# Second MLP product in seven block products

**Trace summary.** One profiled execution on the slowest core, in us unless ns is written; L12 is line 12 of the kernel. 1 busy time (PEld: TensorE's weight loads), 2 busy tenths in 40 slices (PEclk: granted clock), 3 DMA queues, 4 the chain that ended last, 5 costly groups with the idle time before them and its releaser, 6 DMA issues.

```text
span 2634.9 us, 40651 instructions; the slowest of 8 cores (2597.3 to 2634.9 us)
## 1 busy us (share of the span) xinstructions
PE 2572.3 (98%) x12952; PEld 1224.0 (46%) x12952; DVE 1380.3 (52%) x2261; ACT 1070.9 (41%) x1808; POOL 817.2 (31%) x1021
## 2 busy tenths in 40 slices
PE   5899999999999999999999999999999999999998
PEld 2544444444454444444445444444445444445443
DVE  4753446745647334665456633565335753357334
ACT  2432236434434324543434423643543433364323
POOL 5034342543302323243320322322431033314323
PEclk9988899999999999999999999999999999999999
DMA  9988796567754322247555323214445333302322
GB/s 185 214 152 186 159 204 147 121 136 144 217 164 145 119 104 102 60 117 210 173 212 187 109 89 121 89 53 150 148 146 203 133 118 116 126 31 105 117 90 80
DMA packets 122944, 361.33 MB, mean 137 GB/s; under 512 B 24432, under 2 KB 71536, under 8 KB 105712
## 3 DMA queue, kind: packets, MB, share of 16 engines
q1 hardware_dynamic: 73536, 230.67, 25.7%
q0 software_dynamic: 38112, 55.58, 14.6%
q10 hardware_dynamic: 11088, 72.49, 8.1%
HBM read 326.20 MB, written 88.08 MB: 157 GB/s over the span
## 4 chain that ended last, share of the span: by engine, by line
PE 89%; DMA 5%; DVE 3%; issue 1%; SPq 0%; ACT 0%; ACTq 0%; POOL 0%; DVEq 0%; POOLq 0%
PE bank L939 34%; PE bank L851 26%; PE bank L792 11%; PE bank L778 10%; DMA scr_s<-Z 3%; PE bank L922 3%; PE bank L613 2%; DVE Z L446 2%; PE bank L1062 2%; DMA scr_a<-Z 1%; PE bank L723 1%; DMA Z<-scr_s 1%; PE bank L1305 1%; DMA Z<-scr_a 0%; DMA h<-x 0%
## 5 line engine op out<-in xcount | busy, mean ns | idle before, releaser
L939 PE MATMUL bank<-Z 128*128 128x512 bf16 x4096 | 922.3, 383 | 0.0
L446 POOL TENSOR_TENSOR Z<-Z 128x512 bf16<-128x512 f32 x512 | 531.0, 1051 | 748.8 <-ACT Z L836 399.0
L800 DVE TENSOR_TENSOR h<-bank,h 128x512 f32<-128x512 f32 x640 | 431.1, 688 | 486.0 <-PE bank L939 397.0
L939 PEld LDWEIGHTS bank<-Z 128*128 128x128 bf16 x4096 | 402.1, 99 | 484.7 <-issue 39.6
L446 DVE TENSOR_TENSOR Z<-bank,Z 128x512 f32<-128x512 f32 x336 | 232.2, 692 | 490.3 <-PE bank L851 469.7
L851 PE MATMUL bank<-Z 128*128 128x512 f16 x1792 | 435.0, 383 | 7.4 <-DVE Z L446 7.2
L858 ACT ACTIVATE Z<-bank 128x512 f32<-128x512 f32 x336 | 190.2, 589 | 542.9 <-PE bank L851 540.6
L778 PE MATMUL bank<-xnT,Z 128*128 128x512 f16 x1792 | 397.7, 381 | 3.0 <-DVE xnT L625 3.0
L836 ACT ACTIVATE Z<-Z 128x512 f32<-128x512 f32 x336 | 211.5, 629 | 334.0 <-DVE Z L446 333.8
L851 PE MATMUL bank<-xnT,Z 128*128 128x512 f16 x1344 | 330.5, 382 | 0.0
L851 PEld LDWEIGHTS bank<-Z 128*128 128x128 f16 x1792 | 175.7, 99 | 225.7 <-issue 28.9
(11 more groups left out here) (101 smaller groups left out, 1746.6 us busy)
## 6 DMA issues: line engine op xcount, KB each, us to landing
Z<-wcache SPq DMA_DIRECT2D x66, 1024.0 KB, 5.1
Z<-wcache SPq DMA_DIRECT2D x55, 896.0 KB, 4.6
wcache<-Z ACTq DMA_DIRECT2D x29, 1024.0 KB, 9.3
wcache<-Z SPq DMA_DIRECT2D x28, 896.0 KB, 7.3
Z<-w POOLq DMA_DIRECT2D x48, 512.0 KB, 6.5
Z<-wcache ACTq DMA_DIRECT2D x21, 1024.0 KB, 5.7
h<-x SPq DMA_DIRECT2D x32, 512.0 KB, 10.4
Z<-w POOLq DMA_DIRECT2D x16, 1024.0 KB, 14.9
```

What stands on the lines that cost most here:

```text
L446: P.op(eng, lambda e: e.tensor_tensor(out=out, in0=in0, in1=in1, op=op), reads=reads, writes=writes)
L800: small("dve", lambda e: e.tensor_tensor(out=h[:, tb, d * 512:(d + 1) * 512], in0=banks[b][:], in1=h[:, tb, d * 512:(d + 1) * 512], op=ALU ...
L939: r = e.matmul(banks[b][:], lhsT=lhs(kc, tb), rhs=where[slot].v[:, kc, :], start=start and x_ == 0, stop=stop and x_ == len(ks) - 1)
```

**Timings so far.**

- Times of two runs: 2624.2 and 2868.84 us, median 2746.52 us
- The profiled execution's own time: 2637.51 us
- Its span, slowest core: 2634.9 us (cores: 2597.3 to 2634.9 us)
- Granted TensorE clock, mean of a core: 0.984 to 0.996 of full speed
- TensorE busy: 2572.3 us, 98% of the span, 12952 matmuls
- VectorE busy: 1380.3 us, 52%
- ScalarE busy: 1070.9 us, 41%
- GpSimd busy: 817.2 us, 31%
- HBM read and written: 326.20 and 88.08 MB
- The chain that ended last: TensorE 89%, DMA 5%, VectorE 3% of the span

**Computes.**

```python
h = x
for i in range(2):
    # i = 0: convolution mixers; i = 1: chunked spatial gating
    h = h + mixer_i(rms_norm(h, norm_g[i]))
    a = jax.nn.relu(rms_norm(h, mlp_norm_g[i]) @ mlp_w1[i])   # 1024 -> 4096
    h = h + (a * a) @ mlp_w2[i]                               # 4096 -> 1024
return rms_norm(h, final_norm_g)
```

**Modification.** In passes 2 to 4, quarters 0 to 2 of each MLP compute the second product in blocks too: tokens in two halves (tiles of even and of odd number), hidden features in two, outputs in two, with seven products in place of eight. `hsum` makes the sums of `hid` on VectorE, in place for one of them. `block_second` goes over the tokens in pairs of tiles, first pairs 0 and 1, then 2 and 3; every product is added to `h` from PSUM, and a bank goes on to collect the next product. One addition in seven goes over ScalarE and GpSimd. The weight sums are made in the first pass and stored in `wblk`. The fourth quarter and the first pass keep the form of before (`plain_second`, whose matmuls are the old ones). The halves of the first product are regrouped to the same tiles, `hid` and `w2` become float16, all of `w1_1` is stored in the first pass, and the ring has pages of 1 KB, 46 in an MLP, in which a piece takes a run of pages.

```diff
 NTB = 8
-LOW = 4
-NSLOT = 7
+LOW = 32
+WTOP = 46
+WMIX = 56
...
+    wblk = nc.dram_tensor("wblk", [6, 7, 128, 2048], H16, kind="Internal").ap()
...
-        Xs = at(NSLOT * 8 * KB, 4, 4, 512, dt=H16)
-        hid = nx(8, T, dt=B16)
+        Xs = at(WTOP * KB, 4, 4, 512, dt=H16)
         rbuf = [nx(512) for _ in range(10)]
+        hid = nx(4, 4, 512, dt=H16)
+        Hs = nx(3, 4, 512, dt=H16)
...
+        W2ORDER = ("b11", "t3", "t2", "b21", "t1", "t4", "b22")
+        W2PLACE = {"b11": 0, "b21": 1, "t3": 2, "b22": 3, "t1": 4, "t2": 5, "t4": 6}
...
                 for fq in range(4):
                     for m in range(4):
-                        pieces.append((f"w1_{L}", fq, m))
-                    for d in range(2):
-                        pieces.append((f"w2_{L}", fq * 1024, d * 512))
-        assert len(pieces) == n_mt * NPIECE
+                        pieces.append((_mt, f"w1_{L}", fq, m))
+                    if _mt > 0 and fq < 3:
+                        for nm in W2ORDER:
+                            pieces.append((_mt, f"w2_{L}", fq, nm))
+                    else:
+                        for d in range(2):
+                            pieces.append((_mt, f"w2_{L}", fq * 1024, d * 512))
...
+        def summed(i):
+            return isinstance(pieces[i][3], str)
 
         def plain(i):
-            return blocks(i) and pieces[i][1] == 0 and pieces[i][2] < PLAIN
-
-        def first_mt(i):
-            return 1 if pieces[i][0] == "w1_1" and n_mt > 1 else 0
+            return blocks(i) and pieces[i][2] == 0 and pieces[i][3] < PLAIN
 
         def fresh(i):
-            return i // NPIECE <= first_mt(i)
+            return pieces[i][0] == 0
...
+        def split2(i):
+            return pieces[i][1][:2] == "w2" and not summed(i) and pieces[i][2] < 3072
 
         def store_back(i):
-            return i // NPIECE == first_mt(i) and i + NPIECE < len(pieces)
+            return fresh(i) and n_mt > 1
 
         def size(i):
-            return 2048 if plain(i) else 3584 if blocks(i) else 4096
+            return 2048 if plain(i) or summed(i) else 3584 if blocks(i) else 4096
...
         def place(i):
-            wn, r0, _ = pieces[i]
+            _mt, wn, r0, _ = pieces[i]
+            n = size(i) // 512
             last = wn == "w2_1" and r0 == 3072
...
+            top = LOW if low_only[0] or wn.startswith("ev") or last else WMIX if in_mix1[0] and wn.startswith("od") else WTOP
...
+            def fit(lo, hi):
+                best = None
+                for a_ in range(lo, hi - n + 1):
+                    if any(used_[a_:a_ + n]):
+                        continue
+                    key = (max(freed[a_:a_ + n]), a_)
+                    if best is None or key < best:
+                        best = key
+                return None if best is None else best[1]
+
+            tries = [(LOW, top), (0, LOW)] if blocks(i) else [(0, LOW), (LOW, top)]
+            for lo, hi in tries + [(0, top)]:
+                a_ = fit(lo, min(hi, top))
+                if a_ is not None:
+                    live[i] = (a_, n)
+                    return a_
+            return None
...
                 dst, keys = cached(i)
-                P.op("act" if in_mixer[0] else "sp", lambda e: e.dma_start(out=dst, in_=wcache[i % NPIECE][:, 0:size(i)]),
-                     reads=[("wc", i % NPIECE)], writes=keys, dma=f"v{q}")
+                if summed(i):
+                    src, sk = wblk[int(wn[3]) * 3 + r0][W2PLACE[c0]], ("wk", wn, r0, W2PLACE[c0])
+                else:
+                    n_ = cnum[pieces[i][1:]]
+                    src, sk = wcache[n_][:, 0:size(i)], ("wc", n_)
+                P.op("act" if in_mixer[0] else "sp", lambda e: e.dma_start(out=dst, in_=src),
+                     reads=[sk], writes=keys, dma=f"v{q}")
...
         def xsum(c):
+            ev, od = (slice((2 * c + r) * 128, (2 * c + r + 1) * 128) for r in range(2))
             cs = slice(c * 128, (c + 1) * 128)
-            ct = slice(512 + c * 128, 512 + (c + 1) * 128)
-            a11, a12, a21, a22 = xnT[:, 0:4, ct], xnT[:, 4:8, ct], xnT[:, 0:4, cs], xnT[:, 4:8, cs]
+            a11, a12, a21, a22 = xnT[:, 0:4, od], xnT[:, 4:8, od], xnT[:, 0:4, ev], xnT[:, 4:8, ev]
...
-        def relu_sq(src, rkeys, t_, row, col):
+            r = 1 if nm in ("a11", "a12") else 0
+            return ((lambda kc: xnT[:, 4 * j + kc, :].rearrange("p (q r t) -> p q r t", r=2, t=128)[:, :, r, :]),
+                    [("xnT", 2 * q + r, j) for q in range(4)])
...
+        def relu_sq(src, rkeys, t_, row, k, m):
             small("act", lambda e: e.activation(out=t_.v, in_=src, func=AF.Relu), rkeys, t_.k())
-            tt("pool", hid.v[:, col, row * 512:(row + 1) * 512], t_.v, t_.v, ALU.mult, t_.k(),
-               hid.k(col * T + row * 512, col * T + (row + 1) * 512))
+            tt("pool", hid.v[:, 2 * k + row, m, :], t_.v, t_.v, ALU.mult, t_.k(), hk(2 * k + row, m))
+
+        def relu_sq_half(src, rkeys, t_, s_, k, m):
+            small("act", lambda e: e.activation(out=t_.v, in_=src, func=AF.Relu), rkeys, t_.k())
+            tt("pool", hid.v[:, 2 * k:2 * k + 2, m, s_ * 256:(s_ + 1) * 256].rearrange("p r (q t) -> p q r t", q=2),
+               t_.v.rearrange("p (q r t) -> p q r t", q=2, r=2), t_.v.rearrange("p (q r t) -> p q r t", q=2, r=2), ALU.mult,
+               t_.k(), hk(2 * k, m, s_ * 256, s_ * 256 + 256) + hk(2 * k + 1, m, s_ * 256, s_ * 256 + 256))
...
@@ -939,14 +987,164 @@
                         r = e.matmul(banks[b][:], lhsT=lhs(kc, tb), rhs=where[slot].v[:, kc, :],
...
-                P.op("pe", mm, reads=where[slot].k() + [k for kc in ks for k in hid.k(kc * T + tb * 128, kc * T + tb * 128 + 128)],
+                P.op("pe", mm, reads=where[slot].k() + [k for kc in ks for k in hk(2 * (kc // 4) + tb % 2, kc % 4, tb // 2 * 128, tb // 2 * 128 + 128)],
...
+            def plain_second(fq, prev, post, flush):
+                p2 = [take((f"w2_{L}", fq * 1024, d * 512))[0] for d in range(2)]
...
+                form = split2(p2[0]) and store_back(p2[0])
+                if form:
+                    w_a, w_b = (where[i].v.rearrange("p a b -> p (a b)") for i in p2)
+                    ka, kb = (where[i] for i in p2)
+                    lo, hi = slice(0, 2048), slice(2048, 4096)
...
+                for tb in range(NTB):
...
+                    if form and tb == 1:
+                        P.op("act", lambda e: e.dma_start(out=dst[:, 0:2, :], in_=where[p2[0]].v.rearrange(
+                            "p (b a) n -> p b (a n)", b=2)), reads=ka.k(), writes=wkey(0, 1), dma=f"wq{fq % 2}")
+                        tt("dve", ts[0], w_b[:, lo], w_a[:, lo], ALU.subtract, kb.k(0, 2048) + ka.k(0, 2048), tk[0])
+                    if form and tb == 3:
+                        tt("dve", ts[1], w_b[:, hi], ts[0], ALU.subtract, kb.k(2048, 4096) + tk[0], tk[1])
+                    if form and tb == 5:
+                        tt("dve", ts[2], w_a[:, hi], ts[1], ALU.subtract, ka.k(2048, 4096) + tk[1], tk[2])
+                        P.op("act", lambda e: e.dma_start(out=dst[:, 4:7, :], in_=Hs.v.rearrange("p j a n -> p j (a n)")),
+                             reads=Hs.k(), writes=wkey(4, 5, 6), dma=f"wr{fq % 2}")
+                    post(tb)
+                    if fq < 3 and tb >= 2:
+                        prep_to(min((fq + 1) * 6 + tb - 1, (fq + 1) * 6 + 4))
+                if form:
+                    tt("dve", w_b[:, lo], w_b[:, hi], w_b[:, lo], ALU.subtract, kb.k(), kb.k(0, 2048))
+                    P.op("act", lambda e: e.dma_start(out=dst[:, 2:4, :], in_=where[p2[1]].v.rearrange(
+                        "p (b a) n -> p b (a n)", b=2)), reads=kb.k(), writes=wkey(2, 3), dma=f"ws{fq % 2}")
+                flush()
+                for i in p2:
+                    release(i)
+
...
+            HOP = {"a11": (0, 1), "a12": (1, 1), "a22": (1, 0), "s2": (0, 0)}
+            HSUM = {"s1": 0, "s3": 1, "s4": 2}
+            W2OF = {nm: b_ for nm, (a_, b_) in PROD.items()}
+
+            def hsrc(nm):
+                if nm in HSUM:
+                    j = HSUM[nm]
+                    return (lambda m: Hs.v[:, j, m, :]), (lambda m: Hs.k((j * 4 + m) * 512, (j * 4 + m + 1) * 512))
+                k, r = HOP[nm]
+                return (lambda m: hid.v[:, 2 * k + r, m, :]), (lambda m: hk(2 * k + r, m))
+
+            def hsum(m):
+                (a11, k11), (a12, k12), (a22, k22), (a21, k21) = (
+                    (f(m), k(m)) for f, k in (hsrc(nm) for nm in ("a11", "a12", "a22", "s2")))
+                (s1, k1), (s3, k3), (s4, k4) = ((f(m), k(m)) for f, k in (hsrc(nm) for nm in ("s1", "s3", "s4")))
+                tt("dve", s3, a11, a21, ALU.subtract, k11 + k21, k3)
+                tt("dve", s1, a21, a22, ALU.add, k21 + k22, k1)
+                tt("dve", a21, s1, a11, ALU.subtract, k1 + k11, k21)
+                tt("dve", s4, a12, a21, ALU.subtract, k12 + k21, k4)
+
+            def block_second(fq, prev, post):
```

(145 more changed lines are left out.)

82 lines of the change are left out of this document (30 added, 52 removed).

**After the run.** The edit cost 4.1% of the run time.

The changed kernel is slower. Its times are 2723.32 to 2963.26 us (median 2789.02 us of 11 runs), those of the kernel before in the same turns 2624.2 to 3117.56 us (median 2681.16 us of 10 runs). These medians, and some of those of the experiments, hold runs in which a die ran at a lower clock; the ratios leave those out. The ratio here is 1.0411 with a 95% interval of 1.0354 to 1.0468. On the 2633 us that the kernel before takes in the mean of the runs that are left, that is 108 us more.

The account below looks back on a forecast made before the run. TensorE, busy for 98% of the span, was taken as the bound. Saving 62 us less 50 and 5 us of losses gave some 7 us, from 2624 to 2617 us, lowered to 2600 us; range 2560 to 2655 us.

Parts of the forecast that it names:

- 50 us lost again at the heads of the 18 block stages: Heads of block stages: new TensorE waits of 2.5 to 3 us in each of 18 stages, about 50 us.
- 288 matmuls of 0.215 us, 62 us, all of it on the path: Second products, three quarters, two layers, three passes: 288 of 4096 matmuls removed, 0.215 us each, saving 62 us.
- Most of it comes back as new waits: Block stages: most of the 62 us saved returns as waits, with VectorE's additions and sums unevenly spread; about 50 us.
- The price of a sum: VectorE's f16 sums in a block stage: 0.6 us each, estimated between 0.42 us alone and up to 1.26 us held up.
- about 0.7 us before the first product m5: Head of each block stage: TensorE waits about 0.7 us before the first m5.
- 2.2 us: Rest of each block-stage head: 1.3 us around m6, 0.6 us before the next m5, 0.3 us of handing over.
- 5 us in the first pass: First pass: weight sums, larger stores and moved second-layer stores meet DMA engines 50 to 90% busy, costing 5 us.
- The way to the other side that I named: First pass DMA-bound, pieces late in the 1 KB ring: 3 us a stage more, about 2685 us; slower by over 2%: 0.09.

**Why the prediction was wrong.**

The prediction said 2600 us, no change beyond 2%: 62 us saved by the missing matmuls, 50 us lost again at the heads of the 18 block stages, 5 us lost in the first pass. The measured ratio of 1.041 is 108 us. The main cause is the sums of `hid` on VectorE: with the sums alone left out, the kernel took 1.004 of the time before instead of 1.041, 98 us less, while the 24 additions from PSUM in a stage and the shared banks stayed and TensorE waited for none of them. The times of passes below are read between two matmuls that each pass has once, as means over four cores. Point by point:

- "288 matmuls of 0.215 us, 62 us, all of it on the path" holds as far as the runs go. Without the sums, passes 2 and 3 together got shorter by 17 us (1257.4 instead of 1274.8 us) even with waits of 0.95 us in each stage.
- "Most of it comes back as new waits" at the head of a block stage, with VectorE's sums in them, was the right mechanism, and its size was wrong. The price of a sum was right: 0.6 us foreseen, 0.63 us measured in the mean.
- The step that failed is "about 0.7 us before the first product m5". That m5 belongs to the last job of the first MLP product; it goes into the bank of the product before it, m6, and waits for ScalarE's snapshot of that bank. One snapshot was counted. 3.3 us were measured, 18 times. The sums of an earlier feature block had been put into VectorE's queue ahead of the addition of the job before (D4); ScalarE's ReLU waits for that addition, and the snapshot stands behind the ReLU in ScalarE's queue. I followed what the snapshot needs and not what stands before it. With those sums issued after that addition the wait was 0.95 us. The "2.2 us" foreseen for the rest of the head (m6, the next m5, handing over) came to 0.7 us behind the long wait, and to 2.1 us once that was gone. The head thus cost 4.0 us a stage in waits for 2.5 to 3 foreseen.
- A term was missing altogether: the clock. Behind a wait of 3.44 us the granted clock was 0.50 for over 5 us. On core 0 TensorE's busy time in passes 2 and 3 fell by only 18 us (1263.3 to 1245.4 us) where 192 matmuls less are worth 41; the other 23 us came back and make 35 us over three passes. The stretches at 0.50 account for 14 us of the 23 at most (30.7 us of them in the changed kernel, 3.4 us before, at half speed), and in the mean of the eight cores for 20 us; what makes the rest on core 0 is not shown. Idle time grew by 62 us there (8.5 to 70.6 us), 93 us over three passes. So -62 + 93 + 35 = 66 us for the three later passes, beside the 65 us measured (45.5 us in passes 2 and 3, 19.6 us in the fourth). 50 us of losses had been foreseen for the 128 us that came.
- "5 us in the first pass" was mis-sized by ten times: 48 us, or 54 us on the cores whose clock was not down to 0.81 there. I weighed bytes and busy shares and overlooked who waits. With the same blocks stored as soon as they were ready, the first pass took 681.5 us instead of 708.9, 27 us less: the store of the last weight sum held the pages that GpSimd's next load needed, for 12.5 us at the first change of quarter, and GpSimd's squares stood behind that load.
- The way to the other side that I named (DMA engines full, pieces late in the new ring) was not the way it went. On the slowest core no product of the block form waited for a DMA in passes 2 to 4. Without the block form, the ring, the layouts and the moved stores cost 16 us (ratio 1.0061, interval 1.0030 to 1.0093). Its 2685 us don't follow from its terms, either: 18 x 3 us on 2617 us is 2671 us, and the first pass had no number in it.

What stays open: some 15 to 17 us by which the first pass with early stores is still longer than without the block form, 9 us of TensorE's busy time on core 0, and whether sums placed or shared out otherwise would bring the whole kernel below the one before. It was not tried.

**What to carry to other kernels.**

When work is added to an engine off the critical path, list for each of its consumers not only what it needs but what stands before it in each queue on the way; here VectorE's sums reached TensorE through two ScalarE instructions that had nothing to do with them, and moving the sums moved the wait: with them issued later, the wait for the snapshot fell from 59.3 to 17.8 us and the one for an addition to `h` grew from 12.9 to 37.6 us. Saving matmuls at 0.215 us each pays only if the new waits together are shorter than the saving, here 3.4 us in a stage, and if the clock stays up behind them. A load that an engine with other duties issues should not meet a page whose last store is still on its way: store and sum first what the ring wants back first.

**What the runs showed of the hardware.**

- Four f16 sums of 128x512 on VectorE took 1.80 us with GpSimd idle and 3.95 to 4.01 us while GpSimd multiplied from SBUF; each engine's two inputs lay in SBUF. The Trainium skill, "SBUF — State Buffer", section "SBUF: two separate sides", says that a VectorE instruction with two SBUF inputs and a GpSimd instruction that reads SBUF take a shared port pair in turn, each for a whole instruction; the trace agrees in that the sums next to GpSimd's squares double in length.
- On the slowest core of the changed kernel every one of twelve gaps of 3.43 or 3.44 us before TensorE's product was followed by a granted clock of 0.50, and so were four of six gaps of 3.01 to 3.03 us. One fall lasted over 5 us of work, the next was shorter (0.66 in the mean from 1687 to 1692 us). With the waits at 0.95 and 2.25 us a stage, the clock was down to 0.91 in the mean of one stretch of 20 us (1660 to 1680 us) and stayed at 1.00 around the same two waits one stage earlier (1600 to 1625 us). What tells such cases apart is not shown.
- In the first 310 us some cores were granted 0.81 for some 160 us and others of the same execution were not, in the kernel before (4 of 8) as in the changed one (6 of 8). Before, it went with 671.2 us for the first pass instead of 647.8 us. Who compares the first passes of two kernels has to compare cores of the same kind.
- The load of the first pass on the DMA engines is not the trouble it looks like: they were 0.91 to 0.96 busy from 520 to 700 us in the changed kernel, and the same bytes in another order took 27 us less.
